# The second norm's gate of a modulated block: its four pieces moved out of the step of block 0 into the steps of blocks 1 to 4

## What was changed

The pieces 20 to 23 (the gate of the second norm) are no longer loaded and summed in step 0. In each of steps 1 to 4 one of them is loaded into the unused half of the buffer of projection part 1, and summed by VectorE behind the copy of the decayed queries; the load of part 3, which has the same buffer, waits for that sum. The sums lie in the rows of the second gate until step 6, in which TensorE adds over the partitions and the gate's rows are made. The output weights are loaded when 12 sums are done instead of 16.

```diff
+    LATER = 20
+    GATES_AT, LAST_GATE_AT = 1, 6
...
+        order += [("md", 1)] * (s == LAST_GATE_AT)
...
-        order += [("gr0", 1), ("gr1", 1)] * (s == GATES_AT)
+        order += [("gr0", 1), ("gr1", 1)] * (s == LAST_GATE_AT)
...
+        wl = win[:, 1, :, 256:512]
+        late_acc = g.gate[:, 1, :].rearrange("p (n c) -> p n c", c=256)
...
                     for q in range(6):
+                        if q == 3 and 1 <= s <= PIECES - LATER:
+                            sp.wait_ge(late_ready, s)
                         load_win(p, q)
-                        for n in range(ahead, min(PIECES, ahead + (2 if s == 0 else 1 if q >= 2 else 0))) if s <= 0 else ():
+                        if q == 1 and 1 <= s <= PIECES - LATER:
+                            n = LATER + s - 1
+                            sp.dma_start(wl, wad[:, :, n * 256:(n + 1) * 256]).then_inc(late_loaded, 16)
+                        for n in range(ahead, min(LATER, ahead + (2 if s == 0 else 1 if q >= 2 else 0))) if s <= 0 else ():
                             load_ada(n)
                             ahead = n + 1
                     if s == 0:
-                        sp.wait_ge(acc_ready, PIECES - EARLY)
+                        sp.wait_ge(acc_ready, LATER - EARLY)
...
                 def modulation():
-                    pe.wait_ge(acc_ready, PIECES - EARLY)
+                    pe.wait_ge(acc_ready, LATER - EARLY)
                     to = take("md", 0)
-                    for n in (*range(4), *range(12, 16)):
+                    for n in range(4):
...
+                def last_gate():
+                    pe.wait_ge(late_ready, PIECES - LATER)
+                    to = take("md", 1)
+                    for n in range(PIECES - LATER):
+                        for c in range(2):
+                            mm = nc.tensor.matmul(to[:, 2 * n + c:2 * n + c + 1], late_acc[:, n, c * P:(c + 1) * P], one[:], start=True, stop=True)
+                    mm.then_inc(done["md"], 1)
...
+                def last_gate_sum(n):
+                    v.wait_ge(late_loaded, 16 * (n + 1))
+                    modulation_columns(V, late_acc[:, n, :], wl, cs[:, 0, :]).then_inc(late_ready, 1)
+
+                def last_gate_end():
+                    v.wait_ge(done["md"], 2)
+                    V.tensor_tensor(mod[:, 40:48], ring("md", 1)[:, 0:8], vec[:, BIAS + 40:BIAS + 48], ALU.add).then_inc(read["md"], 1)
+                    v.drain()
+                    V.tensor_tensor(gcol[:, 1, :], mod[:, 40:48], vec[:, LN + 24:LN + 32], ALU.mult)
+                    v.drain()
...
                     if m is not None:
                         rowmax(m, 2)
                         decayed_turned(m)
+                    if 1 <= s <= PIECES - LATER:
+                        last_gate_sum(s - 1)
                     if t is not None:
                         mean_x1(t)
...
-                    if s == 0:
-                        ada(12)
-                        ada(13)
                     if m is not None:
                         mixed(m)
                     if p is not None:
                         silu_g(p)
-                    if s == 0:
-                        ada(14)
-                        ada(15)
```

More of the change, by code:

```diff
@@ L168, in stage_front @@
     STEPS = range(-1, NB + 1)
-    GATES_AT = 1
+    LATER = 20
+    GATES_AT, LAST_GATE_AT = 1, 6
     def parts(s):
@@ L265, in stage_front @@
         read = {n: sem(f"{n}_read") for n in "xt cum mt w g0 g1 g2 g3 g4 g5 td in kv oh ht rt s tp bo md gr".split()}
-        (rows_loaded, vec2_loaded, id_loaded, square_loaded, rows_turned, vec_ready, sig, cact, early, early_sum, early_all, acc_ready, diags,
+        (rows_loaded, vec2_loaded, id_loaded, square_loaded, rows_turned, vec_ready, sig, cact, early, early_sum, early_all, acc_ready, late_loaded, late_ready, diags,
          const_loaded, wout_loaded, lb_loaded, lb_ready, lb_exp, cleared,
@@ L269, in stage_front @@
          sink_arg, sink_exp, ssa, msa, rsa, ssh, msh, rsh, mixin_ready, x1_stored, xn2_stored) = map(sem, (
-             "rows_loaded permuted_rows_loaded identity_loaded square_loaded rows_turned vectors_ready c_sigmoid c_silu early_product early_summed early_done ada_summed diag_ready "
+             "rows_loaded permuted_rows_loaded identity_loaded square_loaded rows_turned vectors_ready c_sigmoid c_silu early_product early_summed early_done ada_summed last_gate_loaded last_gate_summed diag_ready "
              "consts_loaded wout_loaded lb_loaded lb_ready lb_exp cleared "
@@ L589, in _ @@
                         modulation()
+                    if s == LAST_GATE_AT:
+                        last_gate()
                     if t is not None:
@@ L608, in _ @@
                         project(p, 0)
-                    if s == GATES_AT:
+                    if s == LAST_GATE_AT:
                         gate_rows(1)
@@ L1033, in ada_end @@
                     v.drain()
-                    V.tensor_tensor(mod[:, 16:48], ring("md", 0)[:, 0:32], vec[:, BIAS + 16:BIAS + 48], ALU.add).then_inc(read["md"], 1)
+                    V.tensor_tensor(mod[:, 16:40], ring("md", 0)[:, 0:24], vec[:, BIAS + 16:BIAS + 40], ALU.add).then_inc(read["md"], 1)
                     v.drain()
@@ L1037, in ada_end @@
                     V.tensor_copy(g.shift[:, 1, :], mod[:, 24:32])
-                    for n in range(2):
-                        V.tensor_tensor(gcol[:, n, :], mod[:, 24 * n + 16:24 * n + 24], vec[:, LN + 8 * (2 + n):LN + 8 * (3 + n)], ALU.mult)
+                    V.tensor_tensor(gcol[:, 0, :], mod[:, 16:24], vec[:, LN + 16:LN + 24], ALU.mult)
+                    v.drain()
[7 more added lines that the diff above has]
+                    V.tensor_tensor(gcol[:, 1, :], mod[:, 40:48], vec[:, LN + 24:LN + 32], ALU.mult)
                     v.drain()
@@ L1044, in gate_diagonal @@
                         v.wait_ge(done["gr"], n)
+                        v.wait_ge(done["rt"], LAST_GATE_AT - 1)
                     for k in range(KD):
@@ L1091, in _ @@
                         gate_diagonal(0)
+                    if s == LAST_GATE_AT:
+                        last_gate_end()
                     if t is not None:
```

## The program it belongs to

```python
c_act = jax.nn.silu(c)
mod = (c_act @ w_ada[l] + b_ada[l])[:, None, :]          # 1024 x 6144
sh1, sc1, ga1, sh2, sc2, ga2 = jnp.split(mod, 6, axis=-1)
h = rmsnorm(x, ln1_pre[l]) * (1.0 + sc1) + sh1
proj = h @ w_in[l]
...                                                      # attention, hgrn2
mix = jnp.concatenate([attn, hg], axis=-1) @ w_out[l]
x = x + ga1 * rmsnorm(mix, ln1_post[l])
h = rmsnorm(x, ln2_pre[l]) * (1.0 + sc2) + sh2
y = hierarchical_moe(h, ...)
x = x + ga2 * rmsnorm(y, ln2_post[l])
```

## Baseline

| what | value |
|---|---|
| time, median of 3 (lowest to highest) | 4594.66 us (4591.79 to 4595.7) |
| profiled execution: own time / span | 4594.66 / 4592.8 us |
| PE busy | 4231.1 us, 92% |
| DVE busy | 2649.5 us, 58% |
| ACT busy | 1409.8 us, 31% |
| mean granted TensorE clock, as a share of full speed | 0.959 |

### One profiled run, no edit

One profiled execution on the slowest core, in us unless ns is written; L12 is line 12 of the kernel. 1 busy time (PEld: TensorE's weight loads), 2 busy tenths in 40 slices (PEclk: granted clock), 3 DMA queues, 4 the chain that ended last, 5 costly groups with the idle time before them and its releaser, 6 DMA issues. The chain is left out here.

```text
span 4592.8 us, 62049 instructions
## 1 busy us (share of the span) xinstructions
PE 4231.1 (92%) x22261; PEld 2580.4 (56%) x22261; DVE 2649.5 (58%) x6146; ACT 1409.8 (31%) x2889; POOL 731.7 (16%) x750
## 2 busy tenths in 40 slices
PE   7799999999985999979979999999979989997998
PEld 5465656565652333325546454545447768776665
DVE  4544343434444333336468999999966655546665
ACT  1133333333220111113357301010147767660000
POOL 0001001010103555542141000000012121000000
PEclk9799999999997999989989999999989989998999
DMA  9755464555524868646573544544463242122331
GB/s 289 239 179 165 160 179 151 181 149 185 138 92 171 332 231 306 229 162 213 152 191 101 160 125 116 151 117 111 140 184 85 66 109 72 45 90 85 115 115 60
DMA packets 661913, 705.33 MB, mean 154 GB/s; under 512 B 195929, under 2 KB 514609, under 8 KB 648689
## 3 DMA queue, kind: packets, MB, share of 16 engines
q1 hardware_dynamic: 570192, 495.68, 36.1%
q0 software_dynamic: 63696, 185.05, 11.9%
q10 hardware_dynamic: 27728, 20.71, 1.4%
HBM read 770.36 MB, written 135.36 MB: 197 GB/s over the span
## 5 line engine op out<-in xcount | busy, mean ns | idle before, releaser
L1972 PE MATMUL l_unit<-l_xT,l_w 128*128 128x512 f32 x2048 | 909.5, 593 | 32.6 <-DMA l_xT<-mid_xn3T 28.9
L1972 PEld LDWEIGHTS l_unit<-l_xT,l_w 128*128 128x128 f32 x2048 | 387.3, 190 | 469.3 <-issue 456.8
L2073 DVE TENSOR_SCALAR_CACHE_REDUCE l_work<-l_score,l_trial 128x384 bf16<-128x384 f32 (+1 forms) x434 | 617.2, 1476 | 8.9
L419 PE MATMUL f_ring<-f_win,f_hT 128*128 128x512 f32 x1024 | 464.4, 610 | 15.9 <-issue 9.1
L1338 PE MATMUL e_ph<-e_gateup,e_rowsT 128*64 128x512 f32 x1536 | 343.9, 600 | 6.8 <-DVE e_rowsT L1505 5.0
L419 PEld LDWEIGHTS f_ring<-f_win,f_hT 128*128 128x128 f32 x1024 | 195.4, 195 | 256.2 <-issue 243.2
L2414 DVE CUSTOM_DVE_ANT_0 sparse_scores<-sparse_s,sparse_pen 128x512 f32<-128x512 f32 (+3 forms) x320 | 182.6, 608 | 184.3 <-PE sparse_s L126 168.1
L527 PE MATMUL f_ring<-f_wout,f_trio 128*128 128x512 f32 x512 | 226.5, 601 | 1.4 <-DVE f_trio L900 1.4
L1338 PEld LDWEIGHTS e_ph<-e_gateup,e_rowsT 128*64 128x64 f32 x1536 | 109.1, 138 | 205.7 <-issue 200.5
L1519 DVE TENSOR_TENSOR e_act<-e_ph,e_sig 128x256 f32<-128x256 f32 x48 | 20.4, 424 | 343.9 <-ACT e_sig L1385 343.9
L1648 PE MATMUL b_pp<-entry_w,b_xT 128*128 128x424 f32 (+1 forms) x512 | 207.7, 559 | 2.3 <-DVE b_xT L1750 2.3
(11 more groups left out here) (423 smaller groups left out, 7211.2 us busy)
## 6 DMA issues: line engine op xcount, KB each, us to landing
f_win<-in_w_in SPq DMA_DIRECT2D x64, 2048.0 KB, 8.3
l_w<-in_w_in SPq DMA_DIRECT2D x144, 512.0 KB
f_win<-in_w_in SPq DMA_DIRECT2D x128, 256.0 KB, 5.0
f_wout<-in_w_ada SPq DMA_DIRECT2D x24, 1024.0 KB, 12.4
mid_ys<-e_out SPq DMA_DIRECT2D x48, 512.0 KB
f_win<-in_w_in SPq DMA_DIRECT2D x16, 1024.0 KB, 6.9
mid_gzT<-l_out SPq DMA_DIRECT2D x64, 256.0 KB
o_gates<-mid_gzT SPq DMA_DIRECT2D x16, 1024.0 KB, 8.8
```

Of the source, the lines that this page charges most:

```text
L419: mm = nc.tensor.matmul(to[:, :], hT[:, k, :], w[:, k, :], start=(k == 0), stop=(k == KD - 1))
L1972: mm = nc.tensor.matmul(pu[n % 2][:, :], w[:, n % WB, k, :], xT[:, t % 2, k, :], start=(k == 0), stop=(k == KD - 1))
L2073: V.tensor_scalar(unread, score(b), at_least(b), None, op, ALU.add, accum_out=count[:, b:b + 1])
```

## Timing with the edit

New time over old: 0.9956, so close to no change.

The changed kernel takes 4573.87 us, the median of five executions (4570.54 to 4580.85). The kernel before took 4595.24 us in six executions beside it. The ratio is 0.9956, with a 95% interval of 0.9946 to 0.9967: about 20 us less (15 to 25). One further execution of the changed kernel took 15067 us at full granted clock, and is left out everywhere here. The profiled execution after is the longest of the five, 4580.85 us with a span of 4579.0 us, so its trace shows a little less gain than the median does.

The account below looks back on a forecast made before the run. It took the kernel to be bound, around the border of blocks 0 and 1, by TensorE waiting for VectorE. With 19 us gained and 1 to 2 lost it forecast 4577 us, range 4571 to 4585.

Parts of the forecast that it names:

- The wait of 19 us goes, of which the four sums are some 17: Border of blocks 0 and 1: TensorE's 19.09 us wait for VectorE's sums goes; columns begin right behind the product.
- The eight moved columns are worth 3.55 us at the border and cost the same in step 6: Modulation columns get 3.55 us shorter at the border; the same time and the gate rows return in step 6.
- The output weights land in time: Output weights are asked for earlier and land 13 us later, before they are used.
- The late sum and the load that it holds back fit into step 1: Step 1: VectorE 4.2 us behind; held load issued about 251.7, there about 260.2, used 265.68; 5 us slack.
- The causal mask and the second norm have room for the late sum too; 1 to 2 us lost in all: Steps 1 to 4: mask and second norm have room; 1 to 2 us lost in step 6 and small shifts.
- two wrong terms: Forecast's gain of 19 us at the border, and its loss of 1 to 2 us in step 6 and small shifts.
- The strongest way to the other side: Sum and held load overrun the slack, four steps lose 7 us each, about 4604 us; slower by over 0.2%: 0.03.

## Looking back

### Why the prediction was right

**The main cause.** TensorE, which was busy 92% of the span, stood 19.09 us at the border of steps 0 and 1, between the last input products of step 0 and the columns that add the sums over the partitions, for the last of sixteen sums on VectorE. The change took four of them, about 4.2 us each, out of that place. With four sums of the same size put back there, and the loads and the moved columns left as changed, the wait was 19.11 us and the time 4599.7 us, level with the kernel before (ratio 1.0004) and 22 us above the changed kernel.

**The wait of 19 us goes, of which the four sums are some 17.** Right. After the change the columns follow at 178.49 us on a product that starts at 164.65 and takes 14.00. The four sums are 16.7 us of VectorE's time (four times 4.17 from start to start); the wait went as a whole because the last sum that is still awaited ends at 173.65 us, ahead of the product's end, and VectorE's mixing of block 0, which stood between the moved sums, is not awaited by the columns any more. The sums need not even be awaited to cost: put back with no semaphore that waits for them, they cost 11 us, as VectorE's later work stood in line behind them. The Trainium skill, page "TensorE: Matmul & The Clock Gate", section "Architectural detail: the array is 16× 32×32, not 1× 128×128", says that VectorE's queue is strictly first in, first out; the trace agrees, with an addition whose input was complete at 183.5 us and that started at 194.61.

**The eight moved columns are worth 3.55 us at the border and cost the same in step 6.** That the columns go from one step to the other was right, the size was not the same at both ends. In step 6 the columns took 1.93 us, where TensorE came to them from work and not from a 19 us wait. The eight that stayed at the border fell from 3.57 to 1.84 us for the same reason. So the border gave 24.0 us, not 22.6 (19.09 + 3.55).

**The output weights land in time.** Right: 12.9 us to landing, asked for at 173.76 us and used at 197.07.

**The late sum and the load that it holds back fit into step 1.** Right for step 1: the load was issued at 228.14 us, loads of its size land in about 8.3 us, and the product that needs it started at 242.15.

**The causal mask and the second norm have room for the late sum too; 1 to 2 us lost in all.** This step failed. It read the room off step 1 alone. The late sum put off the second norm, the second norm put off ScalarE's next sum of squares, and VectorE waits for that one ahead of its later work: in step 2 by 1.2 us of the sum's 4.2. In step 1 this cost nothing; TensorE's wait for the gated queries was 0.67 us before and after. From step 2 on VectorE also makes the choice of experts there, about 4.7 us of small instructions ahead of the gated queries, for which the key-value products wait, so that the 1.2 us reached TensorE: the wait rose from 1.6 to 2.8 us in steps 2 to 4, and the three steps took 242.1 us instead of 236.9. Both have to be there for the long wait. Without the late sums, their loads kept, the three steps took 235.1 us, with waits of 1.6 to 2.0 us. With the choice moved to the end of the step, that wait fell to 0.67 us, but the same work then held up the next step's logits, and the kernel took about 7 us more. Beside what comes back in step 6, which the prediction set against its gains, 5.4 us were lost in steps 2 to 5, rather than 1 to 2.

That the sum of 4577 us came close to the 4573.9 us measured was partly luck, as two wrong terms offset each other. In the traces the border gave 24.0 us and the gate rows that left step 1 gave 1.8; the columns and gate rows in step 6 took 3.5 of it back. That is 22.3 us gained where the prediction had 19, and 5.4 lost where it had 1 to 2: 16.9 us in the balance, against 17 to 18. The strongest way to the other side, four steps (1 to 4) that lose 7 us each, did not come: steps 2 to 4 lost 1.7 us each in the mean, and step 1 none.

### What to carry to other kernels

Where one engine waits at a border for the last of a row of sums on another, count the sums that the next consumer really needs, and move the others to where the producer has idle time. Here the four sums of 4.2 us each were worth 20.4 us at that border, the faster columns behind it included. The price of such a filler has to be read in each kind of step that will hold it, not in the first one alone: a step with one more job in the same queue let the delay through that a step without it had swallowed. Moving the other job instead pays only if its new place has room as well, which is to be read from the wait that stands behind that place.

### What the runs showed of the hardware

TensorE's clock made part of the price. The same eight columns of 128x1 products took 3.57 us behind a wait of 19 us (before, and with the sums put back and awaited) and 1.84 us directly behind products (after, and with the sums awaited by nobody). The granted clock was 0.50 over the first, before, and 1.00 over the second, after: the levels of 1.2 and 2.4 GHz. Also, the eight transposes behind the 128 narrow products (128x1 on 32 columns, 6.5 us) took 1.97 us after the change, although TensorE had not idled, where the same transposes took 1.07 us in later steps. The granted clock fell from 1.00 to 0.50 while those narrow products ran (0.65 in the mean from 180.3 to 186.7 us), and was 0.50 over the transposes. In step 6 the eight columns alone, without the narrow products, left the transposes behind them at 1.07 us.

After waits of 2.8 us in steps 2 to 4 the key-value products took 2.09 us each time. The length of the wait does not settle it alone: in the kernel before, the same products took 1.17 us behind waits of 1.6 us in steps 2 and 3, and 2.09 us behind a wait of 1.62 us in step 7.
